# Unused buffers that move the split weights and the turned tokens to other offsets modulo 256 bytes

**Profile.** One profiled execution on the slowest core, in us unless ns is written; L12 is line 12 of the kernel. 1 busy time (PEld: TensorE's weight loads), 2 busy tenths in 40 slices (PEclk: granted clock), 3 DMA queues, 4 the chain that ended last, 5 costly groups with the idle time before them and its releaser, 6 DMA issues.

```text
span 1387.2 us, 19322 instructions
## 1 busy us (share of the span) xinstructions
PE 1364.8 (98%) x6874; PEld 1140.0 (82%) x6874; DVE 1133.7 (82%) x1154; ACT 1006.9 (73%) x1185; POOL 86.8 (6%) x117
## 2 busy tenths in 40 slices
PE   8999999999999999999999999999999999999997
PEld 7779989988788888888888888888888888888885
DVE  5675655556569999999999999899999989999996
ACT  5664544456548778778877877887787788788775
POOL 1201000000028500000000000000000000000010
PEclk9999999999999999999999999999999999999999
DMA  9457754353479999999999999999999999999960
GB/s 327 168 201 281 292 183 153 127 191 133 165 274 380 392 393 389 392 374 361 386 380 372 359 394 372 364 385 372 371 366 390 370 366 388 373 367 374 386 258 33
DMA packets 180621, 436.96 MB, mean 315 GB/s; under 512 B 4070, under 2 KB 8332, under 8 KB 180572
## 3 DMA queue, kind: packets, MB, share of 16 engines
q1 hardware_dynamic: 176816, 422.74, 82.8%
q0 software_dynamic: 3680, 13.54, 2.7%
q10 hardware_dynamic: 76, 0.02, 0.0%
HBM read 423.18 MB, written 13.11 MB: 315 GB/s over the span
## 4 chain that ended last, share of the span: by engine, by line
PE 93%; DVE 3%; ACT 3%; issue 1%; DMA 0%; ACTq 0%; DVEq 0%
PE ps L1607 26%; PE ps L1608 26%; PE ps L1609 26%; PE ps L1862 3%; PE ps L1864 3%; PE ps L1863 3%; PE ps L2134 2%; DVE w_lo L1054 1%; ACT w_hi L655 1%; DVE xt_lo L1093 0%; PE ps L1634 0%; PE ps L2102 0%; ACT e L710 0%; PE ps L1623 0%; PE ps L1617 0%
## 5 line engine op out<-in xcount | busy, mean ns | idle before, releaser
L1483 DVE TENSOR_TENSOR w_lo<-ring_a,w_hi 128x1024 fp32r<-128x1024 f32 x384 | 460.3, 1224 | 41.7 <-ACT w_hi L931 32.1
L931 ACT ACTIVATE w_hi<-ring_a 128x1024 fp32r<-128x1024 f32 x384 | 399.5, 1059 | 67.2 <-PE ps L1609 67.2
L1483 DVE TENSOR_TENSOR w_lo<-ring_b,w_hi 128x1024 fp32r<-128x1024 f32 x288 | 345.6, 1224 | 27.4 <-ACT w_hi L931 24.5
L1607 PE MATMUL ps<-w_hi,xg_hi 128*128 128x512 f32 x896 | 356.4, 398 | 0.0
L1608 PE MATMUL ps<-w_lo,xg_hi 128*128 128x512 f32 x896 | 353.0, 394 | 0.0
L1609 PE MATMUL ps<-w_hi,xg_lo 128*128 128x512 f32 x896 | 351.6, 392 | 0.0
L931 ACT ACTIVATE w_hi<-ring_b 128x1024 fp32r<-128x1024 f32 x288 | 300.8, 1058 | 55.3 <-PE ps L1609 55.3
L1054 DVE TENSOR_TENSOR w_lo<-ring_a,w_hi 128x1024 fp32r<-128x1024 f32 (+2 forms) x119 | 141.7, 1198 | 115.4 <-ACT w_hi L655 115.3
L655 ACT ACTIVATE w_hi<-ring_a 128x1024 fp32r<-128x1024 f32 (+2 forms) x119 | 121.9, 1033 | 129.7 <-PE ps L1864 65.2
L1607 PEld LDWEIGHTS ps<-w_hi,xg_hi 128*128 128x128 f32 x896 | 168.4, 188 | 38.6 <-DVE w_lo L1483 1.9
L1609 PEld LDWEIGHTS ps<-w_hi,xg_lo 128*128 128x128 f32 x896 | 168.3, 188 | 38.0
(11 more groups left out here) (333 smaller groups left out, 1387.0 us busy)
## 6 DMA issues: line engine op xcount, KB each, us to landing
ring_a<-in_moe_wg SPq DMA_DIRECT2D x40, 2048.0 KB, 9.8
ring_a<-in_moe_wu SPq DMA_DIRECT2D x32, 2048.0 KB, 9.9
ring_b<-in_moe_wd SPq DMA_DIRECT2D x32, 2048.0 KB, 9.7
ring_b<-in_moe_wu SPq DMA_DIRECT2D x24, 2048.0 KB, 10.3
ring_a<-in_moe_wd SPq DMA_DIRECT2D x24, 2048.0 KB, 9.5
ring_b<-in_moe_wg SPq DMA_DIRECT2D x16, 2048.0 KB, 10.4
ring_a<-in_ffn_wg SPq DMA_DIRECT2D x5, 2048.0 KB, 8.7
ring_a<-in_ffn_wu SPq DMA_DIRECT2D x5, 2048.0 KB, 7.8
```

The source lines that it names most:

```text
L931: nc.scalar.activation(w_hi[:, (Q1 + q) % NQ, 0:1024], slot(j % RING2)[:, 1024 * k:1024 * k + 1024], ACT.Copy).then_inc(hi_done, 1)
L1483: v.tensor_tensor(w_lo[:, (Q1 + q) % NQ, 0:1024], slot(j % RING2)[:, 1024 * k:1024 * k + 1024], w_hi[:, (Q1 + q) % NQ, 0:1024].bitcast(F32 ...
L1607: pe.matmul(out_, a_hi, w_hi[:, q, c0:c1], start=first, stop=False)
```

**Starting point.**

| | before |
|---|---|
| measured time, median | 1388.93 us |
| span of the profiled execution | 1387.2 us |
| TensorE matmuls busy | 1364.8 us (98%), 6874 instructions |
| TensorE weight loads busy | 1140.0 us (82%) |
| VectorE busy | 1133.7 us (82%) |
| ScalarE busy | 1006.9 us (73%) |
| granted TensorE clock | full in all 40 slices |
| DMA over the span | 436.96 MB, 315 GB/s |
| chain that ended last | TensorE 93%, VectorE 3%, ScalarE 3% |

**Reference program.**

```
h = x                                                       # (256, 1024)
h = h + even_mixer(rmsnorm(h), w_in_even, ..., w_out_even)  # in 1024 -> 2560, out 1024 -> 1024
h = h + swiglu(rmsnorm(h), ffn_wg, ffn_wu, ffn_wd)          # 1024 -> 2816 -> 1024
h = h + odd_mixer(rmsnorm(h), w_in_odd, ..., w_out_odd)     # in 1024 -> 1184, out 1024 -> 1024
h = h + moe(rmsnorm(h), router, moe_wg, moe_wu, moe_wd)     # 8 experts, top 2, 1024 -> 3584 -> 1024
out = rmsnorm(h)

def swiglu(x, wg, wu, wd):
    return (silu(x @ wg) * (x @ wu)) @ wd
```

**Change tried.** It adds four unused buffers, makes the pitch of the slots of w_hi and w_lo 1088 elements (4352 bytes, 17 times 256) in place of 1048 (4192 bytes, 16 times 256 and 96), and changes the size of two unused buffers. No instruction is added or removed, only addresses differ.

```diff
         ring_a = sbuf("ring_a", [RING1, 4096])
-        w_hi = sbuf("w_hi", [NQ, 1024 + 24], F32R)
-        w_lo = sbuf("w_lo", [NQ, 1024 + 24], F32R)
+        sbuf("pad_lead", [48])
+        w_hi = sbuf("w_hi", [NQ, 1024 + 64], F32R)
+        w_lo = sbuf("w_lo", [NQ, 1024 + 64], F32R)
...
         xn = sbuf("xn", [T, D])
+        sbuf("pad_turned", [8])
         turned = ExitStack()
         xt_hi = sbuf("xt_hi", [KC, S], F32R, on=turned)
         xt_lo = sbuf("xt_lo", [KC, S], F32R, on=turned)
...
-        sbuf("pad_small", [66])
+        sbuf("pad_small", [74])
...
+        sbuf("pad_ob", [56], on=even)
         ob_hi = sbuf("ob_hi", [4, S], F32R, on=even)
         ob_lo = sbuf("ob_lo", [4, S], F32R, on=even)
...
+        sbuf("pad_c", [56], on=odd)
         c_hi = sbuf("c_hi", [5, S], F32R, on=odd)
         c_lo = sbuf("c_lo", [5, S], F32R, on=odd)
...
-        sbuf("pad_rows", [D])
+        sbuf("pad_rows", [512])
```

**Estimate beforehand.** The prediction took TensorE to bound the kernel nearly everywhere. Gains of 10 us (experts), 4 us (dense gate and up) and 1 us (projections and mixers), less 1 us for waits, gave 1375 us, between 1367 and 1387 us.

**Outcome.** Faster: a run takes 1.2% less time than it did.

The changed kernel takes 1372.48 us (median of 4 runs, 1372.17 to 1375.0), the kernel before 1388.85 us in the same session (1388.67 to 1390.04). The ratio is 0.9883, 95% interval [0.9872, 0.9895].

What follows compares the result with a forecast made beforehand.

Steps and rivals of the forecast that it cites:

- TensorE bounds the kernel: Whole kernel: 93% of the chain that ended last is TensorE's own, and matmuls in the expert stage wait for nothing.
- 1 us had been taken off: Whole kernel: 1 us subtracted from the 15 us sum for places where other engines are waited for.
- The experts would gain 10 us: Expert stage: 672 quanta fall from a mean of 1.385 to about 1.37 us, about 10 us, with 5 us of doubt.
- The prediction's rival: Experts: w_lo at 192 makes slot 2 fast; all quanta take 1.40 us, kernel 1395 us; slower by over 0.2%: 0.09.
- The dense gate and up products would gain 4 us: Dense layer: three quarters of 3 x 352 matmuls gain 5 ns each with every slot 64 from the turned tokens.
- The projections and mixers would give 1 us: Projections and mixers: pace varies by about 1% with the slot, giving perhaps 1 us more.
- 14 us forecast: Whole kernel: the terms sum to 15 us, less 1 us for waits, giving 1375 us.

**Why the prediction was right in its direction and sum, and wrong in two of its terms.**

**The main cause.** The pace at which TensorE starts its matmuls depends on the distance modulo 256 bytes between the moving and the stationary operand, and the change gave every slot of the weights the same good distance. The experts gained 13.1 of the 16.2 us by which the profiled execution became shorter: there the mean time between starts fell from 231 to 227 ns. Three runs, each an edit of the changed kernel, show it. With all operands shifted by 128 bytes together, distances kept, an expert product still started every 227 ns and the kernel took 1374.8 us. With the stationary rows alone shifted by 128 bytes and the weights untouched it was 233 ns and 1393.8 us. With the weights alone moved by 64 bytes it was 229 ns and 1384.0 us. Own offsets and equal slots are thereby ruled out as the cause. So is the distance between the weights and the rings that they are split from, since shifting all operands left the rings where they were. That the distance counts modulo 256 shows in the changed kernel, whose slots lie 17 times 256 bytes apart and run alike (227 to 228 ns in each). The measured pace by distance, from kernels in which all slots have the same one:

| distance (moving less stationary) | 512 columns, experts | 512 columns, projections | 256 columns, dense gate and up |
|---|---|---|---|
| 0 | 227 ns | 227 ns | 120 ns |
| 64 | 229 ns | 229 ns | not run |
| 32 | not run | 233 ns | not run |
| 128 | 233 ns | 233 ns | 119 to 120 ns |
| -64 (192) | not run | not run | 113 or 118 ns |
| -32 (224) | not run | not run | 118 ns |

The two 512-column stages agree wherever both were run, though their stationary buffers and the engines' work beside them differ, and the dense down products (512 columns) have 227, 229 and 232 ns at 0, 64 and 128. The table holds for products in a row at one distance. Where the distances are mixed, the time after a product does not follow from its own distance alone. Before the change w_lo of slot 1 stood 32 bytes from the experts' rows and had 230 ns to the next start, not 233. With one stationary buffer of the experts, xg_lo, moved alone, the product that ran while it was loaded was late (232.4 ns) as well as the one that used it (233.7 ns). Which read meets which is open.

The Trainium skill ("TensorE: Matmul & The Clock Gate", section "Step-by-step: what each phase is for") says that TensorE has two independent read ports, one for the moving operand and one for weight loads, and that "Loading the next tile's weights doesn't steal SBUF read bandwidth from the running matmul". By that rule the pace of the matmuls would not change when the stationary rows alone are moved. The runs here do not agree with it for fp32r operands: moving only these rows by 128 bytes made the time between two expert products 5.6 ns longer on average, while a weight load itself lasted 188 ns in both kernels.

**TensorE bounds the kernel, so a faster pace shortens it nearly in full.** This held. Its share of the chain stayed 93%. One wait grew: seven times in the expert stage a weight load, and with it the first product of a quantum, waits for VectorE's remainder, and these waits sum to 3.1 us where the same seven summed to 1.9 before. With a tail that is 0.6 us longer they cost 1.8 us, where 1 us had been taken off. The row of the changed kernel, then that of the kernel before:

```profile
PEld ps L1611 <- DVE w_lo L1487: 3.1, 7, 0.5
...
PEld ps L1607 <- DVE w_lo L1483: 1.9, 7, 0.3
```

The DMA followed: from 560 to 700 us it moved 388 GB/s where it had moved 379.

**The experts would gain 10 us, from quanta of 1.37 us in every slot.** The mechanism was right, the size too small: they gained 13.1 us. The step that failed took the fastest quantum of before, 1.37 us in slot 2, for what a good offset gives. In that slot only w_hi stood at distance 0. Its two products with w_hi had 226 to 228 ns to the next start, but the product with w_lo, at distance 128, had 234. With w_lo at distance 0 as well, a quantum takes 1.36 us. The prediction's rival, that w_lo at 192 was what made slot 2 fast and that all quanta would slow down to 1.40 us, had it the wrong way round.

**The dense gate and up products would gain 4 us, since a distance of 64 makes all slots fast.** The dense layer gained 2.8 us, of which the gate and up products have 1.5 (the times to the next start after their 1056 products sum to 124.9 us before and 123.3 after) and the down products, for which no gain had been counted, 1.3. This step failed: the distance of -64 allows a fast pace and does not fix it. These products run in six blocks of columns. The changed kernel ran at 113 ns in the first three blocks once they were under way and at 118 in the last three, in all four slots. With everything shifted by 128 bytes, distances kept, all ran at 118 from the 73rd product on, and with the stationary rows moved alone, which these products don't read, so did all but the fourth block, which ran at 113. One and the same distance thus has two paces here. In these kernels the pace changed at pauses: where TensorE waited, which it did several times in the first 72 products, or where down products lay between two blocks. What picks one is open. In the kernel before, the one fast slot stood 64 (w_hi) and -64 (w_lo) from the tokens and ran at 113 ns in ten of its eleven quanta; no kernel was run with all slots at a distance of 64. The two paces explain why the kernel with everything shifted was 2.3 us slower than the changed one: its dense layer took 187.6 us in place of 185.4.

**The projections and mixers would give 1 us.** They gave 0.7 before the dense layer and 0.2 after it. With the weight slots moved alone the projections stayed at 233 ns, and that kernel took 1376.9 us; the move of the tokens to 0 is what brought them to 229 ns and the first dense blocks to 113.

**The sum.** That 14 us forecast and 16.4 measured lie so close owes something to luck: the experts gave 3.1 us more than their term, the gate and up products 2.5 less than theirs, and the down products 1.3 that had no term.

**What to carry to other kernels.**

When TensorE streams without waits, read the time between starts by slot of the rotating buffer, not the mean duration: a pace that depends on the slot (here by 2% in the experts and 4% in the dense gate and up products) can be an address effect, which unused buffers remove. Compare the moving and the stationary operand's offsets modulo 256 bytes, make the slot pitch a multiple of 256, and try the distances for each width of the moving operand: what was best for 512 columns (0 here) was the worst tried for 256. Judge a slot by each kind of product in it, as a quantum that looks best may still hold one slow product.

**What was not expected of the hardware.**

- The pace depends on the distance of two operands and not on their places: 227, 229, and 232 to 233 ns at 0, 64 and 128 bytes for 512 columns, in three stages.
- Moving one stationary buffer (xg_lo, used by one product in three) slowed two products in three, to 232.4 and 233.7 ns, and cost the experts 9.2 us.
- The 256-column products have two steady paces, 113 and 118 ns, at one distance. Once under way each lasts to the end of a block of columns, and it can change at the next block (113 to the end of the third and 118 in the last three in one kernel; 118, with 113 in the fourth alone, in another).
